# A hybrid encoder block on eight cores: the last threshold search and mask moved beside the attention's latent heads, their masks given to GpSimd, output transposes one step later

## The chip, the cores and the metric

The program runs on all 8 cores of one Trainium2 chip. Each core computes 1024 of the 8192 output rows (two sequences of 4096 rows, four cores for each). Time is the device time in microseconds (us) of the slowest core. A core has five engines that run their own instruction lists in order and wait for each other on semaphores: PE (TensorE, matmuls and transposes), DVE (VectorE), ACT (ScalarE), POOL (GpSimd) and SP (SyncE, which here only issues DMAs). POOL issues DMAs too.

## The reference

```python
h = rmsnorm(x, g_mix)
c_q, c_kv, k_rope, q_d, k_d, v_d, q_idx, k_idx, w_idx = split(h @ w_in)
# A: 8 "latent" heads, chunk-causal softmax attention over all 4096 keys
q  = rmsnorm(c_q) @ w_qb          # 128 plain + 64 rotary dims a head
kv = rmsnorm(c_kv) @ w_kvb        # keys and values of 8 heads
a  = softmax((qn.kn + qr.kr) * scale, allowed) @ v
# B: 8 "sparse" heads over the 256 keys that an indexer picks for each query
score = sum_h w[t,h] * relu(q_idx[t,h] . k_idx[s])      # -inf where not allowed
_, sel = top_k(score, 256)
b  = softmax(q . k[sel] * scale) @ v[sel]
x = x + concat(a, b) @ w_out
x = x + cross_attention(rmsnorm(x), rmsnorm(mem))        # 4 heads, 256 memory rows
x = x + relu(rmsnorm(x) @ w_up)**2 @ w_down
y = rmsnorm(x)
```

## The kernel before

A core's 1024 query rows are 8 slots of 128, spread over the sequence so that slot s sees 512 (s + 1) keys. The program is four stages, each with an instruction list for every engine, and all engines meet between stages:

1. **Query stage** (to about 350 us): projections of the core's own rows.
2. **Key stage** (350 to 1471 us): for all 32 tiles of 128 rows PE makes keys and values, which are written to DRAM. Beside it the indexer's scores of each slot are made, block by block of 512 keys (`z` and `weigh`). When a slot's scores are complete, DVE looks for the threshold that leaves 256 keys: a maximum, a minimum, and then `NBIS` = 18 halvings (`SEARCH`), each a pass that counts the scores over the threshold (`count`) and two small steps (`over`, `next`). Then it compares the scores with the threshold (`mk`), 1024 keys at a time, PE transposes the 0/1 mask, ACT copies it out (`mt`), and SP stores it to `maskT_scr`. The order of the pieces is written by `key_schedule`, which puts a piece of search into the list where its model of DVE's clock lags that of PE. The last slot, 7, gets its scores at the very end of the stage, so that its search and mask stand behind everything else.
3. **Attention stage** (1471 to 1941 us): 16 heads, 8 latent and then 8 sparse, each of `NS` = 22 steps. A step u is `S` and, `LAG` = 3 steps later, `V`. `S`: PE multiplies queries and keys of up to 1024 (key, query) columns into one of two PSUM buffers `pS`, ACT takes the exponential into one of five buffers `PT`, and DVE multiplies by a mask: for latent heads only the diagonal 128 columns of each key tile (`zmT`, L1470), for sparse heads all of them (`maskT`, L1475). `V`: PE multiplies `PT` with the values into three banks `pO`. When a bank is complete, `O` divides it by the sum (DVE, L1486 and L1488), and `T` transposes the result (PE, L1570) and copies it (DVE, L1494). `T` stands one step behind its `O`. The first `V` of a head may not overwrite a bank before the head ahead has divided it. All `T` share one PSUM buffer `px` with a side job, `memory`, in which the 256 memory rows are normalised (`sq`, `xb`), transposed (`mt`), their weights scaled (`fold`) and their keys and values made (`kc`, `vc`). Its items stand at every third step from u = 60.
4. **Rest** (from 1941 us): output projection, cross attention, MLP. For each slot `order` lists the last part of the output projection (`out`), the cross attention's scores (`cs`), values (`cv`), transposed result (`ct`) and projection (`co`), the normalisation (`sq`, `xb`) and its transposes (`turn`). The 8 slots run through this as a pipeline, in which `order += on(i - 2, ...)` means the slot two behind.

The first heads' tensors are loaded at the start of the attention stage, in this order on SP: K, Q, rotary Q and V of head 0, the same for head 1, the masks, and the memory rows. POOL loads `zmT` and the two memory weights of 2 MB each at that moment.

Of the kernel before, what the change touches and what calls it, by code (L numbers as in the profile page):

```python
# [17 lines left out]
D = 2048  # L18
# [82 lines left out]
def key_schedule():  # L101
# [36 lines left out]
    def weigh():  # L138
# [102 lines left out]
def build_program():  # L241
# [88 lines left out]
    with ExitStack() as top:  # L330
# [9 lines left out]

        fixed = Sems(nc, top)
# [91 lines left out]
        with ExitStack() as st:  # L433
# [5 lines left out]
            wq = sbs(st, "wq0", 1, [128, 16, 512], BF16)  # L439
# [62 lines left out]
            wq += sbs(st, "wq", 1, [128, 16, 512], BF16) + [wkVa]  # L502
# [333 lines left out]
        with ExitStack() as st:  # L836
# [17 lines left out]
            KnS = sbs(st, "KnT_st", 2, [128, 2, 512], BF16)  # L854
            KdS = sb(st, "KdT_st", [128, 8, 256], BF16)
# [61 lines left out]
            with nc.Block() as block:  # L917
                @block.sync
                def _(sp):
                    w = Once(sp)  # L920
                    for x in order:
# [20 lines left out]
                        elif kind == "kn" and x[2] % 2 == 1:  # L942
# [3 lines left out]
                            sp.dma_start(out=KnT_scr[:, h - 1:h + 1, g * 512:(g + 1) * 512], in_=KnS[(h // 2) % 2][:]).then_inc(st_kn[(h // 2) % 2].up(16), 16)  # L946
                        elif kind == "proj" and x[2] == 4 and x[1] % 2 == 1:
                            t = x[1]
                            w.wait_ge(kd_T, t + 1)
                            sp.dma_start(out=KdT_scr[:, :, (t - 1) * 128:(t + 1) * 128], in_=KdS[:]).then_inc(st_kd.up(16), 16)  # L950
# [16 lines left out]
                    w.wait_ge(st_m, 16 * SB[NQ])  # L967
# [132 lines left out]
                def _(dve):  # L1100
# [48 lines left out]
                    for x in order:  # L1149
# [63 lines left out]
                        elif kind == "mk":  # L1213
# [5 lines left out]
                            dve.tensor_scalar(out=mask[0][:, 0:128 * nb], in0=sc[s % 2][:, 1024 * c:1024 * c + 128 * nb], scalar1=bs[s % 2][:, 3:4],  # L1219
# [3 lines left out]
                def _(pe):  # L1223
                    w = Once(pe)
                    for n, x in enumerate(order):
# [31 lines left out]
                        elif x in tuse:  # L1257
# [13 lines left out]
                            else:  # L1271
                                m, nb = mpart(x)
                                w.wait_ge(m_done, m + 1)
                                srcs = [mask[0][:, j * 128:(j + 1) * 128] for j in range(nb)]
# [39 lines left out]
        R = [None, None, sb(top, "R2", [128, 8192], BF16), sb(top, "R3", [128, 8192], BF16)]  # L1314
# [4 lines left out]
        with ExitStack() as st:  # L1319
# [9 lines left out]
            xm = sb(st, "xm", [128, D], F32)  # L1329
# [9 lines left out]
            rsum = sbs(st, "rsum", 3, [128, 3], F32)  # L1339
            NS = len(STEPS)  # L1340
            LAG = 3
            (zeros, q_in0, q_in1, r_in0, r_in1, st_m, zm_in, k_in0, k_in1, v_in0, v_in1, z_full, r_done, m_dve, pv_done, n_rec,
             n_done, x_full, o_T, w_g, xm_in, x_sq, x_var, x_rs, x_bf, w_k, w_v, w_fold, m_T, kc_d, vc_d, ones) = sems(
# [719 lines left out]
```

## Time and profile before

| | us |
|---|---|
| two runs before | 3164.89 and 3288.91, median 3226.9 |
| the profiled execution's own time | 3162.26 |
| its span on the slowest core (core 7) | 3160.5 |
| spans of the 8 cores | 3104.7 to 3160.5 |
| PE busy | 2486.6 (79%) |
| DVE busy | 1409.6 (45%) |
| ACT busy | 1192.1 (38%) |
| POOL busy | 863.3 (27%) |

The profile shows one execution on the slowest core. A busy share is an average over stages with different limits, so the stages are read one by one below. An idle time is put down to the instruction that ended it, its releaser. PEclk is the clock that PE was granted, as a share of its full 2.4 GHz.

### The profile page before, as it was taken

The numbers are of one execution on the slowest core, as the hardware profiler recorded it, in microseconds if no ns is written. First come the engines' busy times: TensorE is split into PE (matmuls) and PEld (weight loads), VectorE is DVE, ScalarE is ACT, GpSimd is POOL, SyncE is SP. The second block draws the span as 40 slices with busy tenths as digits, with TensorE's granted clock in tenths as the row PEclk, the third lists the DMA queues.
The fourth block names the chain that finished last, engine by engine and source line by source line (L and its number), as shares of the span: only waits on it lengthen the run. The fifth ranks groups of instructions, "written<-read, shape, count | busy, mean of one in ns | idle before, by whom it ended". The sixth has DMA issues, their size and how long they took to land. (4 is left out here: it accounts for less than half of the span.)

```text
span 3160.5 us, 45957 instructions; the slowest of 8 cores (3104.7 to 3160.5 us)
## 1 busy us (share of the span) xinstructions
PE 2486.6 (79%) x14928; PEld 1219.8 (39%) x14928; DVE 1409.6 (45%) x2708; ACT 1192.1 (38%) x1731; POOL 863.3 (27%) x1568
## 2 busy tenths in 40 slices
PE   1676577788889888701889777877899999999995
PEld 0232233333333333200656554355444444444442
DVE  4323223254576685783242663234243433334334
ACT  1321234455555565501656774033222222222223
POOL 1112232233322222100000000011355555555555
PEclk9886799899999999955999999988999999999998
DMA  9774457877434333104625224501425243342513
GB/s 152 157 142 81 103 120 126 136 139 136 84 67 70 57 63 60 44 13 89 192 88 138 91 99 102 158 4 31 77 54 107 54 92 69 73 88 54 107 27 120
DMA packets 151398, 289.70 MB, mean 92 GB/s; under 512 B 46976, under 2 KB 107776, under 8 KB 140544
## 3 DMA queue, kind: packets, MB, share of 16 engines
q0 software_dynamic: 22848, 129.05, 22.8%
q1 hardware_dynamic: 128320, 157.72, 20.1%
q8 instruction: 128, 2.10, 0.3%
q14 instruction: 102, 0.84, 0.1%
HBM read 360.60 MB, written 55.18 MB: 132 GB/s over the span
## 5 line engine op out<-in xcount | busy, mean ns | idle before, releaser
L1959 PE MATMUL pm<-OT,R 128*128 128x512 bf16 x2048 | 465.1, 381 | 0.0
L1884 DVE TENSOR_TENSOR x<-pm,x 128x512 f32<-128x512 f32 x256 | 176.3, 691 | 546.2 <-PE pm L1965 546.2
L1138 DVE TENSOR_SCALAR_CACHE_REDUCE junkI<-score,bis 128x512 uint8<-128x512 f32 (+7 forms) x144 | 376.2, 2612 | 17.6 <-DVE bis L1134 1.5
L1750 POOL TENSOR_TENSOR x<-et,x 128x512 f32<-128x512 f32 x256 | 341.8, 1336 | 137.7 <-ACT et L1805 137.2
L1244 PE MATMUL pmA<-wkA,xx 128*128 128x512 bf16 (+1 forms) x1536 | 336.6, 375 | 27.4 <-DVE Vd_st L1179 9.0
L1446 ACT ACTIVATE PT<-pS 128x1024 bf16<-128x1024 f32 (+3 forms) x352 | 296.1, 868 | 146.2 <-PE pS L1547 93.5
L1959 PEld LDWEIGHTS pm<-OT,R 128*128 128x128 bf16 x2048 | 201.2, 98 | 243.2 <-issue 4.1
L1083 ACT ACTIVATE relu<-pz 128x1024 bf16<-128x1024 f32 x288 | 276.3, 1027 | 4.2 <-PE pz L1293 3.6
L1805 ACT ACTIVATE et<-pm 128x512 f32<-128x512 f32 x256 | 152.3, 597 | 273.8 <-PE pm L1965 273.8
L1965 PE MATMUL pm<-R,aT 128*128 128x512 bf16 x1024 | 236.3, 385 | 21.0 <-DVE x L1884 21.0
L1965 PE MATMUL pm<-R,kidx 128*128 128x512 bf16 x1024 | 231.5, 379 | 0.0
L1244 PEld LDWEIGHTS pmA<-wkA,xx 128*128 128x128 bf16 x1536 | 149.8, 101 | 201.3 <-issue 72.9
L1543 PE MATMUL pS<-QT,KT 128*128 128x512 bf16 (+3 forms) x768 | 193.9, 329 | 34.2 <-DMA QrP<-Qr_scr 17.1
L1800 ACT ACTIVATE rt<-pm 128x512 f32<-128x512 f32 x128 | 76.4, 597 | 369.6 <-PE pm L1959 369.6
L1563 PE MATMUL pO<-V,PT 128*128 128x129 bf16 x2304 | 192.5, 221 | 28.1 <-DVE Ot L1488 19.9
L1563 PEld LDWEIGHTS pO<-V,PT 128*128 128x128 bf16 x2304 | 157.5, 98 | 86.3 <-issue 32.8
L819 PE MATMUL pmB<-wq,xqT 128*128 128x512 bf16 x512 | 123.6, 400 | 61.6 <-DVE wq L675 61.6
L1965 PEld LDWEIGHTS pm<-R,aT 128*128 128x128 bf16 x1024 | 100.9, 99 | 146.7 <-issue 29.9
L1244 PE MATMUL pmA<-wkVb,xx 128*128 128x512 bf16 x512 | 126.5, 404 | 33.0 <-ACT Vd_st L1064 25.0
L1815 DVE TENSOR_SCALAR R<-R,g_mlp 128x512 bf16<-128x512 bf16 x256 | 149.7, 646 | 0.0
L1965 PEld LDWEIGHTS pm<-R,kidx 128*128 128x128 bf16 x1024 | 100.2, 98 | 120.8
L1244 PE MATMUL pmA<-wkVa,xx 128*128 128x512 bf16 x512 | 122.0, 394 | 19.3 <-DVE KnT_st L1185 19.3
(252 smaller groups left out, 3017.8 us busy)
## 6 DMA issues: line engine op xcount, KB each, us to landing
xaA<-x_all SPq DMA_DIRECT2D x64, 512.0 KB, 6.1
R<-w_up POOLq DMA_DIRECT2D x16, 2048.0 KB, 12.7
R<-w_down POOLq DMA_DIRECT2D x16, 2048.0 KB, 19.2
xx<-xT_all POOLq DMA_DIRECT2D x32, 512.0 KB, 6.7
Vm_scr<-Vm_st SPq DMA_DIRECT2D x16, 516.0 KB, 13.1
Vd_scr<-Vd_st SPq DMA_DIRECT2D x16, 516.0 KB, 15.3
V<-Vm_scr SPq DMA_DIRECT2D x8, 1032.0 KB, 8.5
V<-Vd_scr SPq DMA_DIRECT2D x8, 1032.0 KB, 8.2
```

Source lines behind the costliest of these rows:

```text
L1083: act.activation(out=rl[r % 6][:], in_=pz[r % 2][:], func=AF.Relu).then_inc(r_done.up(), 1)
L1138: op = dve.tensor_scalar(out=jk[:, 0:c1 - c0], in0=sc_[:, c0:c1], scalar1=b[:, 3:4], scalar2=0.0, op0=ALU.is_ge, op1=ALU.add, accum_out=b[ ...
L1244: op = pe.matmul(p_[:, 0:nn], lhsT=xT[t % 2][:, c, :], rhs=wt[:, c, c0:c0 + nn], start=c == 0, stop=c == 15)
L1446: act.activation(out=packed(PT[u % 5], STEPS[i]), in_=pieces(pS[u % 2], STEPS[i]), func=AF.Exp, scale=(192.0 if hh < 8 else 128.0) ** -0.5 ...
L1543: op = pe.matmul(pS[u % 2][:, a * pitch + c0:a * pitch + c1], lhsT=KT[hh % 2][:, ks], rhs=QT[hh % 2][:, qs], start=True, stop=hh >= 8)
L1563: op = pe.matmul(pO[s // 3][:, 129 * (s % 3):129 * (s % 3) + 129], lhsT=P_[:, a, 128 * (s - g):128 * (s - g + 1)], rhs=V[hh % 2][:, kt, :] ...
L1750: pool.tensor_tensor(out=xs_, in0=et[k % 2][:], in1=xs_, op=ALU.add).then_inc(e_add.up(), 1)
L1805: act.activation(out=et[k % 2][:], in_=pm[u % 6][:], func=AF.Copy).then_inc(e_act.up(), 1)
L1815: dve.tensor_scalar(out=wt[:, c, :], in0=wt[:, c, :], scalar1=gml[:, c:c + 1], scalar2=None, op0=ALU.mult).then_inc(w_fold.up(), 1)
L1884: dve.tensor_tensor(out=xs_, in0=pm[u % 6][:], in1=xs_, op=ALU.add).then_inc(added.up(), 1)
L1959: op = pe.matmul(p_[:], lhsT=wt[:, c, fb * 128:(fb + 1) * 128], rhs=hmT[:, c, half * 512:(half + 1) * 512], start=c == 0, stop=c == 15)
L1965: op = pe.matmul(p_[:], lhsT=aT[ch % 2][:, fb, s * 128:(s + 1) * 128], rhs=Wd[1 if ch % 2 == 0 else 3][:, fb, g * 512:(g + 1) * 512], star ...
```

## The change

- `key_schedule` leaves out slot 7's search and mask. The stage ends when slot 6's mask is stored.
- The attention stage takes them over: 20 search groups (maximum; minimum with the start values; 18 halvings) stand at the places 2, 6 and 13 of each head from head 0, and behind them four pieces of mask (`mk`, and `mp`, which transposes into `px` and lets DVE copy straight into `maskT`). Slot 7's scores, and the mask and junk buffers, lie in two tensors `R2`, `R3` that now live through the whole program. Masks of slots 0 to 6 are loaded in seven DMAs instead of one.
- POOL, not DVE, multiplies the latent heads' 176 steps by `zmT`.
- `memory` comes after the mask. Its weights, which lie in `R2` and `R3`, are loaded once the mask is done, and its second 128 rows have a buffer of their own.
- `T` stands two steps behind `O`. At the start of each head but the first, one `S` is issued ahead of its turn, in front of the head's first `V`.
- In the rest stage `ct` and `cs` stand behind `query` and ahead of `co`.

```diff
-                for i, (o, j, c) in enumerate(SEARCH[s]):
+                for i, (o, j, c) in enumerate(SEARCH[s] if s < NQ - 1 else ()):
...
-                for c in range((s + 2) // 2):
+                for c in range((s + 2) // 2) if s < NQ - 1 else ():
...
             for u in range(16 * NS + LAG):
-                order += [("S", u)] if u < 16 * NS else []
+                if u < 16 * NS and not (u > LAG + 1 and (u - 1 - LAG) % NS == 0):
+                    order += [("S", u)]
+                if u + 1 < 16 * NS and u > LAG and (u - LAG) % NS == 0:
+                    order += [("S", u + 1)]
...
-                    if (v - 1) % NS in BANK_STEP and v > 0:
-                        order += [("T", (v - 1) // NS, BANK_STEP[(v - 1) % NS])]
-                if u >= 60 and u % 3 == 0 and memory:
+                    if (v - 2) % NS in BANK_STEP and v > 1:
+                        order += [("T", (v - 2) // NS, BANK_STEP[(v - 2) % NS])]
+                if search and (u - LAG) % NS in (2, 6, 13):
+                    order += search.pop(0)
+                elif not search and last_mask and u % 2 == 0:
+                    order += last_mask.pop(0)
+                elif not last_mask and u % 3 == 0 and memory:
                     order += [memory.pop(0)]
...
-                    pool.dma_start(out=wk_c, in_=wkc).then_inc(w_k.up(16), 16)
-                    pool.dma_start(out=wv_c, in_=wvc).then_inc(w_v.up(16), 16)
...
+                        if kind == "S" and x[1] < 8 * NS:
...
+                            w.wait_ge(r_done, u + 1)
...
+                            pool.tensor_tensor(out=P_[:, :, 0:128], in0=P_[:, :, 0:128], in1=m, op=ALU.mult).then_inc(m_pool.up(), 1)
+                        elif x == ("mp", 3):
...
+                            w.wait_ge(x_full, xuse[x] + 1)
+                            pool.dma_start(out=wk_c, in_=wkc).then_inc(w_k.up(16), 16)
+                            pool.dma_start(out=wv_c, in_=wvc).then_inc(w_v.up(16), 16)
...
-                            w.wait_ge(m_dve, u + 1)
+                            w.wait_ge(*((m_pool, u + 1) if hh < 8 else (m_dve, u + 1 - 8 * NS)))
```

The lists show it as follows. In all of them `x3` is the number of equal instructions in a row.

DVE before, where the key stage passes into the attention stage: `score_98` holds slot 7's scores, and the first row is the last of its 18 counts.

```order
L1138 TENSOR_SCALAR junkI,bis_103<-score_98,bis_103 128x4096
L1143 SCALAR_TENSOR_TENSOR bis_103<-bis_103 128x1
L1145 SCALAR_TENSOR_TENSOR bis_103<-bis_103 128x1
L1219 TENSOR_SCALAR mask_100<-score_98,bis_103 128x1024 x4
L917 UNCONDITIONAL_BRANCH
L1455 UNCONDITIONAL_BRANCH
L1470 TENSOR_TENSOR PT_139<-PT_139,zmT 128x128
```

DVE after, at the same place: `score_96` holds slot 6's scores, `R_8` those of slot 7; the two branches mark the change of stage, and `pO_126` is the first bank of head 0.

```order
L1222 TENSOR_SCALAR R_9<-score_96,bis_10 128x1024 x3
L1222 TENSOR_SCALAR R_9<-score_96,bis_10 128x512
L920 UNCONDITIONAL_BRANCH
L1496 UNCONDITIONAL_BRANCH
L1518 TENSOR_REDUCE bis_11<-R_8 128x1
L1520 TENSOR_REDUCE bis_11<-R_8 128x1
L1522 TENSOR_TENSOR bis_11<-bis_11 128x1
L1524 TENSOR_SCALAR bis_11<-pow_4,bis_11 128x18
L1527 TENSOR_TENSOR R_8<-R_8,xbm 128x512
L1530 TENSOR_SCALAR bis_11<-bis_11 128x1
L1562 RECIPROCAL rsum_135<-pO_126 128x3
L1564 TENSOR_TENSOR Ot_116<-pO_126,rsum_135 128x384
```

Slot 7's search has passed behind the branch, in front of and between the divisions of the heads, and the products with `zmT` have left DVE.

PE before, at the end of head 0 and the start of head 1 (`V_123` and `V_124` are their values, `Ot_126` and `Ot_127` head 0's second and third bank after division):

```order
L1563 MATMUL pO_137<-V_123,PT_139 128x129 x8
L1570 MATMUL px_138<-identb,Ot_126 128x128 x3
L1543 MATMUL pS_133<-QT_116,KT_122 128x512 x2
L1547 MATMUL pS_133<-QrP_118,kropeT 128x512 x2
L1563 MATMUL pO_137<-V_123,PT_140 128x129 x4
L1543 MATMUL pS_134<-QT_116,KT_122 128x512 x2
L1547 MATMUL pS_134<-QrP_118,kropeT 128x512 x2
L1563 MATMUL pO_135<-V_124,PT_141 128x129 x3
L1563 MATMUL pO_136<-V_124,PT_141 128x129 x3
L1563 MATMUL pO_137<-V_124,PT_141 128x129 x2
L1570 MATMUL px_138<-identb,Ot_127 128x128 x2
```

PE after, at the same place (`V_115` is head 1's values, `Ot_118` the third bank of head 0):

```order
L1639 MATMUL pO_128<-V_114,PT_131 128x129 x4
L1646 MATMUL px_129<-identb,Ot_117 128x128 x3
L1619 MATMUL pS_125<-QT_107,KT_113 128x512 x2
L1623 MATMUL pS_125<-QrP_109,kropeT 128x512 x2
L1619 MATMUL pS_124<-QT_107,KT_113 128x512
L1619 MATMUL pS_124<-QT_107,KT_113 128x384
L1623 MATMUL pS_124<-QrP_109,kropeT 128x512
L1623 MATMUL pS_124<-QrP_109,kropeT 128x384
L1639 MATMUL pO_126<-V_115,PT_132 128x129 x3
L1639 MATMUL pO_127<-V_115,PT_132 128x129 x3
L1639 MATMUL pO_128<-V_115,PT_132 128x129 x2
L1639 MATMUL pO_126<-V_115,PT_133 128x129 x3
```

The second bank's transpose has moved behind the last `V` of head 0, the third's (which follows after two more rows) behind the second `V` of head 1, and two `S` stand ahead of head 1's first `V`.

PE in the rest stage before, for one slot (L1930 is `query`, L1910 `ct`, L1950 `co`, L1937 `cs`, L1906 `turn`):

```order
L1910 MATMUL ptD_171<-identb,Oc_tok 128x128 x4
L1906 MATMUL ptD_172<-identb,kropeT 128x128 x8
L1906 MATMUL ptD_171<-identb,kropeT 128x128 x8
L1930 MATMUL pm_169<-hTD,R_113 128x128 x64
L1950 MATMUL pm_170<-R_114,OcT 128x512 x4
L1950 MATMUL pm_165<-R_114,OcT 128x512 x4
L1950 MATMUL pm_166<-R_114,OcT 128x512 x4
L1950 MATMUL pm_167<-R_114,OcT 128x512 x4
L1937 MATMUL pm_168<-QcT,KcT 128x128 x4
```

PE after, for one slot (L2011 is `query`, L1991 `ct`, L2018 `cs`, L2031 `co`, L1987 `turn`):

```order
L1987 MATMUL ptD_162<-identb,kropeT 128x128 x8
L1987 MATMUL ptD_163<-identb,kropeT 128x128 x8
L2011 MATMUL pm_160<-hTD,R_8 128x128 x64
L1991 MATMUL ptD_162<-identb,Oc_tok 128x128 x4
L2018 MATMUL pm_161<-QcT,KcT 128x128 x4
L2018 MATMUL pm_156<-QcT,KcT 128x128 x4
L2031 MATMUL pm_157<-R_9,OcT 128x512 x4
```

`ct` has passed behind `query`, and `cs` ahead of `co`.

## Rows read from the trace of the kernel before

**Rows 1.** Stages: start:end, length; busy us PE, PEld, DVE, ACT, POOL; PEclk, DMA share, GB/s.

```profile
1350.00:1471.00 121.00, 4.05 (x32) 3.10 (x32) 97.65 (x82) 4.69 (x5) 0.00 (x0) 0.50 0.06 14
1471.00:1500.00 29.00, 8.67 (x26) 3.19 (x27) 0.90 (x4) 5.27 (x5) 3.51 (x6) 0.56 0.95 198
1500.00:1752.00 252.00, 217.71 (x2099) 151.20 (x2097) 83.63 (x291) 154.88 (x180) 2.21 (x4) 0.98 0.43 133
1752.00:1941.00 189.00, 145.24 (x1588) 104.59 (x1588) 122.61 (x247) 140.89 (x172) 0.00 (x0) 1.00 0.23 88
2053.00:2240.00 187.00, 133.94 (x1188) 96.28 (x1189) 74.54 (x145) 59.49 (x72) 22.22 (x20) 0.82 0.18 33
```

**Rows 2.** DVE's costliest group from 1346.9 to 1452 us: slot 7's counts.

```profile
L1138 DVE TENSOR_SCALAR_CACHE_REDUCE junkI<-score,bis 128x4096 uint8<-128x4096 f32 x18 | 80.6, 4479 | 2.2 <-DVE bis L1134 0.2
```

**Rows 3.** PE's waits from 1500 to 1752 us: total, times, longest.

```profile
PE px L1570 <- DVE Ot L1488: 14.9, 15, 1.7
PE pS L1543 <- ACT PT L1446: 8.6, 4, 6.4
PE pO L1563 <- DVE Ot L1488: 6.2, 7, 1.0
```

**Rows 4.** PE's waits from 1752 to 1941 us.

```profile
PE px L1570 <- DVE Ot L1488: 23.1, 17, 1.6
PE pO L1563 <- DVE Ot L1488: 13.8, 8, 1.7
```

**Rows 5.** ACT's waits in one sparse head, 1799.4 to 1823.2 us.

```profile
ACT PT L1446 <- PE pS L1543: 5.2, 4, 1.7
```

**Rows 6.** Timeline: the last mask copies of slots 6 and 7, the next stage's start.

```profile
1351.68 0.60 ACT L1097 ACTIVATE mTst<-ptrA 128x512 bf16<-128x512 bf16 x1 [2.71 <-DMA maskT_scr<-mTst]
...
1467.36 1.02 ACT L1097 ACTIVATE mTst<-ptrA 128x1024 bf16<-128x1024 bf16 x1 [2.73 <-DMA maskT_scr<-mTst]
1471.14 1.84 POOL L1422 MEMSET QrP<- 128x1024 bf16 x2 [163.92 <-POOLq L917]
...
1498.47 1.03 PE L1563 MATMUL pO<-V,PT 128*128 128x129 bf16 x8 [7.49 <-DMA V<-Vm_scr]
```

**Rows 7.** DMA issues, 1380 to 1530 us: KB each, median us to landing.

```profile
V<-Vm_scr SPq DMA_DIRECT2D x3, 1032.0 KB, 24.6
...
R<-wkc POOLq DMA_DIRECT2D x1, 2048.0 KB, 29.6
```

**Rows 8.** DMA issues, 1530 to 1660 us.

```profile
V<-Vm_scr SPq DMA_DIRECT2D x4, 1032.0 KB, 8.3
```

**Rows 9.** POOL's products of two tensors over the whole span, by shape.

```profile
L327 POOL TENSOR_TENSOR kd_tok<-ropetmpD 128x64 bf16<-128x64 f32 x64 | 20.4, 319 | 9.7 <-POOL ropetmpD L322 0.9
...
L991 POOL TENSOR_TENSOR dgR<-ident,wrow 128x512 bf16<-128x512 bf16 x8 | 8.4, 1053 | 0.0
```

**Rows 10.** Timeline: POOL beside a count of slot 6 on DVE.

```profile
1306.07 3.95 DVE L1138 TENSOR_SCALAR_CACHE_REDUCE junkI<-score,bis 128x3584 uint8<-128x3584 f32 x1
...
1306.63 0.32 POOL L327 TENSOR_TENSOR kd_tok<-ropetmpD 128x64 bf16<-128x64 f32 x1
```

**Rows 11.** Timeline, rest stage: POOL's small power (L1731), DVE around it.

```profile
2133.81 1.29 DVE L1848 TENSOR_SCALAR kropeT<-x,stxD 128x2048 bf16<-128x2048 f32 x1
2134.00 1.50 POOL L1731 TENSOR_TENSOR stxD<-stxD,mhalf 128x1 f32<-128x1 f32 x1 [3.30 <-DVE stxD L1837]
...
2136.23 0.68 DVE L1860 COPY hTD<-ptD 128x1024 bf16<-128x1024 bf16 x1
```

**Rows 12.** Groups of the side job, 1500 to 1752 us.

```profile
L1511 DVE TENSOR_SCALAR R<-R,g_mem 128x512 bf16<-128x512 bf16 x32 | 9.1, 348 | 0.0
...
L1583 PE MATMUL px<-memT,R 128*128 128x256 bf16 x64 | 7.6, 272 | 0.6 <-DVE OT L1494 0.6
...
L1589 PE MATMUL px<-R,memT 128*128 128x512 bf16 x32 | 7.2, 379 | 0.0
```

**Rows 13.** PE's longest wait from 2053 to 2240 us.

```profile
PE ptD L1910 <- DVE Oc_tok L1870: 35.5, 8, 7.1
```

More of the change, by code:

```diff
@@ L338, in build_program @@
         kidx = sb(top, "kidx", [128, S], BF16)
+        R = [None, None, sb(top, "R2", [128, 8192], BF16), sb(top, "R3", [128, 8192], BF16)]
+        jk = R[3][:, 0:2048].bitcast(U8)
+        mask = R[3][:, 2048:3072]
+        bs = sbs(top, "bis", 2, [128, 9 + NBIS], F32)
         fixed = Sems(nc, top)
@@ L1218, in _ @@
                                 w.wait_ge(t_full, tuse[mkey[m - 1]] + 1)
-                            dve.tensor_scalar(out=mask[0][:, 0:128 * nb], in0=sc[s % 2][:, 1024 * c:1024 * c + 128 * nb], scalar1=bs[s % 2][:, 3:4],
+                            dve.tensor_scalar(out=mask[:, 0:128 * nb], in0=sc[s % 2][:, 1024 * c:1024 * c + 128 * nb], scalar1=bs[s % 2][:, 3:4],
                                               scalar2=None, op0=ALU.is_ge).then_inc(m_done.up(), 1)
@@ L1273, in _ @@
                                 w.wait_ge(m_done, m + 1)
-                                srcs = [mask[0][:, j * 128:(j + 1) * 128] for j in range(nb)]
+                                srcs = [mask[:, j * 128:(j + 1) * 128] for j in range(nb)]
                             for j, src in enumerate(srcs):
@@ L1365, in build_program @@
             memory += [("fold", i) for i in range(8)] + [("kc", h) for h in range(4)] + [("vc", m) for m in range(2)]
+            srch = SEARCH[NQ - 1]
+            cuts = [n for n, x in enumerate(srch) if x[0] in ("max", "min", "count")] + [len(srch)]
+            search = [[("search", i) for i in range(a, b)] for a, b in zip(cuts, cuts[1:])]
+            last_mask = [[("mk", 0)]] + [[("mp", c), ("mk", c + 1)] for c in range(3)] + [[("mp", 3)]]
             order = []
             for u in range(16 * NS + LAG):
-                order += [("S", u)] if u < 16 * NS else []
+                if u < 16 * NS and not (u > LAG + 1 and (u - 1 - LAG) % NS == 0):
+                    order += [("S", u)]
+                if u + 1 < 16 * NS and u > LAG and (u - LAG) % NS == 0:
+                    order += [("S", u + 1)]
                 if u >= LAG:
@@ L1424, in _ @@
                     pool.dma_start(out=zmT_t[:], in_=zmT).then_inc(zm_in.up(16), 16)
-                    pool.dma_start(out=wk_c, in_=wkc).then_inc(w_k.up(16), 16)
-                    pool.dma_start(out=wv_c, in_=wvc).then_inc(w_v.up(16), 16)
-                    for i in range(2):
-                        w.wait_ge(x_var, i + 1)
-                        pool.tensor_tensor(out=stx[:, i, 2:3], in0=stx[:, i, 1:2], in1=mhalf[:], op=ALU.pow).then_inc(x_rs.up(), 1)
-                    w.wait_ge(x_full, xuse["kc", 3] + 1)
@@ L1457, in _ @@
                     w = Once(dve)
-                    w.wait_ge(zm_in, 16)
+                    b_, steps, n = bs[(NQ - 1) % 2], 0, S
                     for x in order:
                         kind = x[0]
-                        if kind == "S":
+                        if kind == "S" and x[1] >= 8 * NS:
                             u = x[1]
-                            hh, step = u // NS, STEPS[u % NS]
-                            g, kts, n, pitch = step
+                            g, kts, ncol, pitch = step = STEPS[u % NS]
@@ L1499, in _ @@
                             w.wait_ge(x_rs, i + 1)
-                            dve.tensor_scalar(out=xbm[:], in0=xm[:], scalar1=stx[:, i, 2:3], scalar2=None, op0=ALU.mult).then_inc(x_bf.up(), 1)
+                            dve.tensor_scalar(out=xbm[:], in0=xm[i], scalar1=stx[:, i, 2:3], scalar2=None, op0=ALU.mult).then_inc(x_bf.up(), 1)
                         elif kind == "mt":
@@ L1570, in _ @@
                                 op = pe.transpose(out=pt[:, j, :], in_=Ot[b][:, j, :], identity=identb[:])
+                            op.then_inc(x_full.up(), 1)
+                        elif kind == "mp":
+                            w.wait_ge(m_done, x[1] + 1)
+                            for j in range(8):
+                                op = pe.transpose(out=pt[:, j, :], in_=mask[:, j * 128:(j + 1) * 128], identity=identb[:])
                             op.then_inc(x_full.up(), 1)
```

126 lines of the change are left out of this document (90 added, 36 removed).

## The prediction

> **What bounds the kernel now.** I read the busy times by stage first, because a share over the whole span mixes limits. In [rows 1] the reader is to see five stretches around the change. From 1350 to 1471 us PE works 4.05 us of 121 and DVE 97.65: the chip waits for slot 7's search, 18 counts of 4.48 us [rows 2] and what lies around them. From 1471 to 1500 PE has 8.67 of 29 us while the DMA engines are 95% busy: head 0 waits for its tensors. From 1500 to 1752, the latent heads, PE is the bound: 217.7 of 252 us. From 1752 to 1941, the sparse heads, PE (145.2) and ACT (140.9 of 189) are nearly level and neither is full. From 2053 to 2240 PE works 133.9 of 187 us at a clock of 0.82. Then I read who ended PE's idle time in the middle stretches. In the latent heads it is 14.9 us for `T` on the division, 6.2 us for a head's first `V` on the same division, and 8.6 us for ACT, 6.4 of them in one wait [rows 3]. In the sparse heads it is 23.1 and 13.8 us for the division [rows 4]. Those waits starve ACT too: 5.2 us in one head of 23.8 [rows 5].
>
> **Part 1, the search leaves the end of the key stage.** ACT's last mask copy of slot 6 ends at 1351.68 + 0.60 = 1352.3, that of slot 7 at 1467.36 + 1.02 = 1468.4; the next stage's first instruction comes at 1471.1, 2.8 us later [rows 6]. That 2.8 stays, and PE's 32 instructions of the stretch [rows 1] are slot 7's 32 transposes, so that nothing else is left to end late. Term: **-116.1 us**.
>
> **Part 2, the start of the attention stage.** The first `V` runs at 1498.5, 27.3 us after the stage begins, released by its values' DMA [rows 6]. That DMA lands after 24.6 us [rows 7], and after 8.3 us when little else moves [rows 8]. The two weights of 2 MB on POOL's queue [rows 7] now come 150 steps later. The engines moved 198 GB/s [rows 1]; K, Q, rotary Q and V of head 0 (2.4 MB by their shapes) and `zmT` (1 MB), 3.6 million bytes, take 18 us at that rate, and the first issues cost some 1 or 2 us more. Term: **-8 us**; bounds 0 (the queue's own pace) and -15 (the 8.3 us).
>
> **Part 3, the latent heads.** *DVE.* 20 groups of search at 97.65 / 20 = 4.9 us of work each [rows 1], three a head, are 15 us in a head of 25. From place 13 to the next division at step 19 there are six steps of about 1.15 us (217.7 us less the side job's 14.8, by 176 steps): 6.9 us against 4.9. From place 2 to step 11 there are nine of the wider steps, over 10 us, against two groups, 9.8. That is close; a division that comes 1 us late costs 1 us a head, 8 in all, and is in the bounds.
>
> *POOL.* A product costs it 0.319 us for 64 columns and 1.053 for 512 [rows 9], so 1.64 ns for each column more: 0.42 us for 128, 0.63 for 256. A head needs 16 x 0.42 + 4 x 0.63 + 2 x 1.05 = 11.3 us of 25. Between the end of `S` and its `V` PE has three steps, 3.45 us; exponential (154.9 / 180 = 0.86), product (0.42) and some 0.5 for handing over are 1.8, so 1.6 us are left. So I cost the product at nothing, under the cover of `LAG`. In its list POOL also waits for the mask transposes before it issues the weights, and for DVE's variance ahead of the two powers; both find their releaser done or one step away, and a step of delay fits into the 1.6.
>
> *Does DVE's count stop POOL?* Beside a count that began at 1306.07 POOL's product took 0.32 us [rows 10], its mean [rows 9]; beside a scaling of 1.29 us POOL's power took 1.50 us and ended 0.4 us after it [rows 11]. So some DVE instructions stop POOL and the count does not. The Trainium skill, page "SBUF — State Buffer", section "SBUF: two separate sides", states that DVE and GpSimd share one pair of SBUF ports as an exclusive lock, held for a whole instruction by a DVE instruction in a two-port mode or with two SBUF inputs. Its page "VectorE: DVE Perf Modes", section "The perf-mode tier table", puts an f32 `tensor_scalar` from SBUF into such a mode. By that rule the counts would hold POOL off, which is rival A; the trace agrees with the lock but not with the count having it, since 4096 columns in 4.48 us are 1.09 ns each [rows 2].
>
> *PE.* The waits for `T` average 1.0 us and reach 1.7 [rows 3]; one more `S` and `V`, 1.15 us, now stands before each, and no mask product stands ahead of the division on DVE. I leave 2 of 14.9. The wait of the first `V` is under 1.0 us and gets an `S` of about 0.9 us ahead of it: I leave 1 of 6.2. The 6.4 us are ACT held in its square by the second memory rows, which now have a buffer and come early: I leave 1 of 8.6. That is 25.7 gained. The side job's products, 7.6 + 7.2 = 14.8 us [rows 12], go to the sparse heads. The mask's 32 transposes come in: 4.05 us at half clock [rows 1], 2 at full. Term: -25.7 - 14.8 + 2 = **-39 us** (rounded); bounds -28 (half of the division's waits stay, transposes 4) and -47 (all 34 idle us go).
>
> **Part 4, the sparse heads.** ACT's four starved times in a head, 5.2 us, come from two `T` and the head's start. `T` behind one more step frees the first; at the start the new list has two `V` and a `T` without an `S` between, so I keep one wait of 1.7 us, the longest of [rows 5]. Gain: 3.5 x 8 = 28. Against it the side job now stands in heads 8 and 9. PE's 14.8 us come in pieces of 2 and 4 us, and PE has no slack there: 13. The scaling's 9.1 us on DVE [rows 12], which is busy 122.6 of 189 us and now has these products in its way, cost 3. The weights are asked for some 27 steps, 31 us, ahead of the first scaling; the first of them took 29.6 us in a crowd [rows 7], so I add nothing, and up to 10 in the bound. Term: -28 + 16 = **-12 us**; bounds +8 (half the gain, 22 of cost) and -26 (work hidden).
>
> **Part 5, the rest stage.** PE waits 35.5 us for `ct`, 4.4 for each slot [rows 13]. But `query`, which now stands ahead of it, needs the copy of `hT` that DVE makes directly behind the same division, ending at 2136.23 + 0.68 = 2136.9 [rows 11]. So PE waits for that instead and gains about 1 us a slot; then `cs`, in front of `co`, waits for ACT's copy of the query and takes the 1 us back. Only the last slots, which have no `query`, gain. Term: **-2 us**; bounds +6 and -8.
>
> **Sum.** 116.1 + 8 + 39 + 12 + 2 = 177. The profiled execution took 3162.3 us beside its span of 3160.5, which is close to the faster of the two runs shown (3164.9) and 2% under their median. 3162.3 - 177 = **2985 us**.
>
> **Rivals.**
> *A. The counts lock POOL out.* A product that comes as a count starts waits 4.48 us, 1.6 are covered, 20 counts: 20 x 2.9 = 58, so 3043. For it: [rows 11]. Against: [rows 10], if a row of slot 6 speaks for all.
> *B. The waits change their name.* The division is late behind the search, the sparse heads stay as they are or lose to the side job, and the first `V` is not earlier: terms 0, -28, +8 and +6 beside the -116.1, so 3032. For it: Part 5 shows how a wait passes to the next instruction, and DVE's places 2 to 11 are tight.
> *C. More is hidden.* All the good bounds: 116 + 15 + 47 + 26 + 8 = 212, so 2950. For it: PE's idle time in the latent heads is all named and all addressed.
> *D. Slower: POOL paces the latent heads.* If a product with its handing over takes more than a step, PE runs at POOL's pace. The gains, 177 us over 176 steps, are used up at 1.0 us more than a step, a turn of 2.15 us; at 2.5 it is 176 x 1.35 = 238 lost, 3223. Against it: 1.05 us for four times the columns [rows 9]. For it: no row shows POOL on these tiles.
> *E. It doesn't shorten the key stage,* because something that the search hid ends as late. Against: PE's 32 instructions. It would give some 3100.
>
> **How the numbers follow.** Forecast 0.64, A 0.06, B 0.14, C 0.12, D 0.02, E 0.02. The range reaches from C to A, 2950 to 3045, and holds all but D, E and the outer tails. A measurement of this kernel tells 2%, 63 us, from no change: all but D and E lie beyond that, so faster 0.96, same 0.02, slower 0.02.
>
> **What would show it.** In the new profile: the attention stage beginning some 2.8 us after slot 6's last copy; first `V` about 19 us later; no wait of PE's `V` on POOL, and POOL's 128-column product near 0.42 us beside counts and without; `T` without waits; heads of 25 and 20.4 us, with two longer ones, 8 and 9; in the rest stage the wait of `ct` replaced by one of `turn` or `query`. Most wrong would make it: products over 1.5 us, divisions held up by counts, or a `fold` that waits for its weights.

## The result, and the profile after

The changed kernel took 3002.1 us in the median of 12 runs, the one before 3192.7 in the median of 10 on the same chip. These medians include executions in which part of the chip ran at a lower clock; the ratio, 0.9464 with a 95% interval of 0.9432 to 0.9497, leaves them out. The profiled execution has a span of 3001.9 us (before 3160.5). The prediction was 2985, in a range of 2950 to 3045.

Since a kernel's eight cores differ by some 60 us, I give stage lengths as means over the cores, each worked out from the core's own records: to POOL's first MEMSET of the attention stage, from there to the first `V`, to the last division of head 7, to that of head 15, and to the end.

| stage | before | after | change | forecast |
|---|---|---|---|---|
| to the attention stage | 1453.4 | 1339.3 | -114.1 | -116.1 |
| its start, to the first `V` | 23.8 | 17.9 | -5.9 | -8 |
| latent heads | 253.9 | 212.7 | -41.2 | -39 |
| sparse heads | 187.7 | 180.1 | -7.6 | -12 |
| rest stage | 1217.9 | 1228.0 | **+10.1** | **-2** |
| span | 3136.7 | 2977.9 | -158.8 | -177 |

The stretches after, on core 3 (start:end, length; busy us of PE, PEld, DVE, ACT, POOL; PEclk, DMA share, GB/s), answer to [rows 1]:

```profile
1359.00:1377.50 18.50, 5.32 (x21) 2.02 (x22) 9.24 (x4) 4.14 (x4) 3.29 (x6) 0.60 0.88 243
1377.50:1580.00 202.50, 194.60 (x1953) 136.62 (x1951) 119.18 (x159) 148.19 (x174) 92.84 (x174) 0.99 0.45 141
1580.00:1772.00 192.00, 166.73 (x1776) 119.58 (x1774) 135.39 (x294) 148.59 (x180) 4.82 (x7) 1.00 0.39 114
...
1883.00:2070.00 187.00, 131.48 (x1157) 96.59 (x1156) 70.10 (x136) 58.68 (x71) 20.46 (x19) 0.81 0.16 30
```

In the latent heads PE is now busy 96% of the time, and POOL, which did 2.2 us there, does 92.8. In the rest stage nothing improved: 131.5 busy us of 187, against 133.9.

The stage's start (timeline; in brackets idle time and what ended it) answers to [rows 6]:

```profile
1356.43 0.60 ACT L1100 ACTIVATE R<-ptrA 128x512 bf16<-128x512 bf16 x1 [2.71 <-DMA maskT_scr<-R]
1359.37 1.84 POOL L1446 MEMSET QrP<- 128x1024 bf16 x2 [47.28 <-POOLq L920]
...
1371.06 1.01 PE L1619 MATMUL pS<-QT,KT 128*128 128x512 bf16 x2 [16.50 <-DMA QrP<-Qr_scr]
...
1377.24 0.62 PE L1639 MATMUL pO<-V,PT 128*128 128x129 bf16 x8
```

Slot 6's last copy ends at 1357.0 and the stage begins 2.3 us later; the search is gone from the key stage. The first `V` comes 17.9 us after that, and it is now the rotary queries' DMA that ends the wait.

PE's waits in the latent heads (1377 to 1580 us), to [rows 3]; total, times, longest:

```profile
PE px L1651 <- DVE R L1545: 3.0, 1, 3.0
PE pS L1619 <- ACT PT L1487: 2.0, 2, 1.4
PE px L1651 <- DVE OT L1570: 0.7, 1, 0.7
```

and in the sparse heads (1580 to 1772 us), to [rows 4]:

```profile
PE px L1646 <- DVE Ot L1564: 10.3, 16, 1.2
PE pS L1619 <- ACT PT L1487: 4.9, 14, 0.4
PE pO L1639 <- DVE Ot L1564: 4.8, 8, 1.4
```

The waits for the division are gone from the latent heads, and no `V` waits for POOL. One new wait stands there: the mask's transposes (L1651) wait 3.0 us, once, for its first piece. In the sparse heads 15.1 of 36.9 us are left. The heads, by the last division of each: 25.0 us for heads 1 to 5 (28.0 in quiet heads of before), 32.7 and 30.6 for heads 6 and 7, 23.0 and 34.6 for heads 8 and 9, 20.8 for heads 10 to 14 (23.8 to 24.1 before).

POOL's products, grouped by shape (x count | busy us, mean ns | idle before), answer to [rows 9], and the counts to [rows 2]:

```profile
L1459 POOL TENSOR_TENSOR PT<-PT,zmT 128x128 bf16<-128x128 bf16 x128 | 55.6, 435 | 100.7 <-ACT PT L1487 100.3
L1459 POOL TENSOR_TENSOR PT<-PT,zmT 128x256 bf16<-128x256 bf16 x32 | 21.5, 672 | 19.5 <-ACT PT L1487 19.1
L1459 POOL TENSOR_TENSOR PT<-PT,zmT 128x512 bf16<-128x512 bf16 x16 | 18.1, 1153 | 6.9 <-ACT PT L1487 6.9
```

Forecast were 0.42, 0.63 and 1.05 us. The line of the counts (ns: shortest, median, longest; first and last start) shows them as long as before:

```profile
L1533 DVE TENSOR_SCALAR_CACHE_REDUCE R<-R,bis x18: 4469/4471/4481, 1392.1 to 1534.7; 128x4096 uint8<-128x4096 f32 x18
```

The rest stage, PE's waits from 1883 to 2070 us, to [rows 13]:

```profile
PE ptD L1987 <- DVE kropeT L1929: 34.7, 13, 5.2
PE ptD L1987 <- DVE hTD L1941: 9.0, 6, 2.9
PE pm L2018 <- ACT QcT L1870: 4.5, 7, 0.8
```

The 35.5 us for `ct` are gone, and these three, 48.2 us, have grown: turns that wait for a scaling (L1929; 8.6 us of it stood there before) or for the copy of `hT`, and `cs` for ACT's copy of the query. PE's waits of the whole stretch sum to 55.5 us, against 53.9 before.

### The profile page after: what moved, and what is told of

It is laid out like the page before. It is cut to its first block and busy times, and to the rows that moved or that the text cites. A ratio compares the mean times of both kernels' runs of the same rounds, so it can differ in the third digit from the quotient of the medians.

```text
span 3001.9 us, 45945 instructions; the slowest of 8 cores (2941.3 to 3001.9 us)
## 1 busy us (share of the span) xinstructions
PE 2487.8 (83%) x14928; PEld 1221.6 (41%) x14928; DVE 1360.2 (45%) x2540; ACT 1188.9 (40%) x1727; POOL 958.5 (32%) x1744
## 3 DMA queue, kind: packets, MB, share of 16 engines
q0 software_dynamic: 22848, 129.05, 24.1%
## 5 line engine op out<-in xcount | busy, mean ns | idle before, releaser
L825 PE MATMUL pmB<-R,xqT 128*128 128x512 bf16 x512 | 124.8, 403 | 62.1 <-DVE R L681 62.1
L1141 DVE TENSOR_SCALAR_CACHE_REDUCE R<-score,bis 128x512 uint8<-128x512 f32 (+3 forms) x72 | 168.9, 2346 | 8.9 <-DVE bis L1137 0.8
L2046 PEld LDWEIGHTS pm<-R,aT 128*128 128x128 bf16 x1024 | 101.3, 99 | 146.0 <-issue 30.2
## 6 DMA issues: line engine op xcount, KB each, us to landing
Vd_scr<-Vd_st SPq DMA_DIRECT2D x16, 516.0 KB, 14.8
```

The lines of the kernel that those rows point to most:

```text
L1141: op = dve.tensor_scalar(out=jk[:, 0:c1 - c0], in0=sc_[:, c0:c1], scalar1=b[:, 3:4], scalar2=0.0, op0=ALU.is_ge, op1=ALU.add, accum_out=b[ ...
L2046: op = pe.matmul(p_[:], lhsT=aT[ch % 2][:, fb, s * 128:(s + 1) * 128], rhs=Wd[1 if ch % 2 == 0 else 3][:, fb, g * 512:(g + 1) * 512], star ...
```

## Experiments

Twelve kernels, each the changed one with one edit except where said. They ran on other chips than the first result: before took 3142.5, 3157.4 and 3140.1 us (median) beside the three groups of four, so they are compared by ratio to it and by stage lengths. A ratio can't tell 7 us (0.2%); the stage lengths can. Heads agree between cores mostly within 1 us. In the rest stage most cores lie within 4 us of the median core, some further (up to 11.5 us in rest_back), so for it the median core stands (before 1217.9, changed 1228.8). The six kernels below that keep the changed kernel's order there take 1226.7 to 1229.4 on all three chips, so the chip is not what moves this stage.

| kernel | ratio, 95% interval | latent | sparse | rest |
|---|---|---|---|---|
| changed | 0.9464, 0.9432 to 0.9497 | 212.7 | 180.1 | 1228.8 |
| rest_back | 0.9478, 0.9431 to 0.9525 | 212.4 | 180.1 | 1221.3 |
| ct_back | 0.9505, 0.9462 to 0.9547 | 212.8 | 180.1 | 1228.9 |
| cs_back | 0.9472, 0.9425 to 0.9519 | 212.8 | 180.0 | 1225.4 |
| turn_one | 0.9610, 0.9559 to 0.9660 | 217.6 | 204.4 | 1227.8 |
| mask_dve | 0.9590, 0.9546 to 0.9634 | 258.4 | 180.1 | 1227.3 |
| few_counts | 0.9471, 0.9405 to 0.9538 | 208.1 | 180.1 | 1226.7 |
| turn_three | 0.9453, 0.9413 to 0.9494 | 215.3 | 181.4 | 1227.6 |
| rest_new | 0.9460, 0.9423 to 0.9497 | 212.3 | 180.1 | 1215.4 |
| rest_free | 0.9358, 0.9330 to 0.9387 | 212.1 | 180.0 | 1177.1 |
| best | 0.9321, 0.9296 to 0.9345 | 209.5 | 180.3 | 1175.8 |
| s_one | 0.9507, 0.9476 to 0.9539 | 209.7 | 183.4 | 1227.1 |
| pool_pad | 0.9509, 0.9461 to 0.9556 | 213.8 | 180.1 | 1229.4 |

**The rest stage: is it the order?**

```diff
 # rest_back: both moves; ct_back: the first alone; cs_back: the second alone
+order += on(i - 2, ("ct", i - 2))
 order += on(i - 3, ("turn", 8 + i - 3, 0), ("turn", 8 + i - 3, 1))
 order += on(i - 1, ("query", i - 1))
...
-order += on(i - 2, ("ct", i - 2))
-order += on(i - 1, ("cs", i - 1, 0), ("cs", i - 1, 1))
 order += on(i - 2, *[("co", i - 2, g) for g in range(4)], ("sq", 8 + i - 2))
+order += on(i - 1, ("cs", i - 1, 0), ("cs", i - 1, 1))
```

rest_back. 

> The changed kernel with the rest stage's order of before: `ct` again ahead of the turns of slot i-3, `cs` again behind `co`. What is asked: the changed kernel's rest stage (from the load of g_cross to the end) takes 1226 us in the mean of the cores where it took 1216 before; does the new order cost these 10 us? Theory 1, the chain of a slot: `co` stands at the head of a chain (add, ACT's square, variance, power, scaling, turn) that the next slots wait for, and the new order puts two turns, `query` and `cs` ahead of it. Then the stage returns to about 1216 us and the kernel comes to about 2992 us, 10 below the changed kernel's 3002. Theory 2, something that the attention stage leaves behind (a weight that lands later, since the stage before is now shorter): the order does nothing to it, the stage stays at 1226 and the kernel at 3002. Theory 3, the forecast of the prediction, that the new order is worth 2 us: 3004.

ct_back. 

> The changed kernel with `ct` alone put back ahead of the turns of slot i-3; `cs` stays ahead of `co`. Of theory 1's 10 us in the rest stage: if the place of `ct` carries them (it now stands behind two turns and `query`, some 7 us of PE's work at the stage's clock), the stage falls to about 1218 us and the kernel to 2994. If `cs` ahead of `co` carries them (it waits for ACT's copy of the query, and `co` stands behind it), the stage stays within 3 us of 1226. By theory 2 nothing changes.

cs_back. 

> The changed kernel with `cs` alone put back behind `co`; `ct` stays behind `query`. If `cs` ahead of `co` carries the 10 us, the stage falls to about 1218 us and the kernel to 2994; if the place of `ct` carries them, the stage stays within 3 us of 1226. If both places are needed, this run and the one with `ct` alone give some 5 us each. By theory 2 nothing changes.

(The expectations count the stage from the load of g_cross, some 2 us after the division from which the table counts.) With both moves undone the stage falls by 7.5 us in the median core, to 3.4 above before; two of its cores ran at a clock of 0.92 and stand at 1232, the other six at 1217 to 1222. So theory 1 holds for most of it, 7.5 of 10.9 us between the medians, and theory 2 is out as its cause. Putting back `cs` alone gives 3.4 us, `ct` alone none: with `cs` still ahead of `co`, PE waits for `ct` again (40.5 us), and for ACT's copy (5.9). Its waits in ct_back, 1860 to 2047 us:

```profile
PE ptD L1991 <- DVE Oc_tok L1951: 40.5, 8, 7.1
PE ptD L1987 <- DVE kropeT L1929: 7.6, 6, 4.1
PE pm L2018 <- ACT QcT L1870: 5.9, 7, 0.8
```

**A third and a fourth order of the rest stage.** rest_new and rest_free, of one slot:

```diff
 # changed:   out, sq(i) | xb(8+i-3) | cv | turn(i-1) | turn(8+i-3) | query | ct | cs | co, sq(8+i-2) | xb(i)
-# before:    out, sq(i) | xb(8+i-3) | cv | turn(i-1) | ct | turn(8+i-3) | query | co, sq(8+i-2) | cs | xb(i)
+# rest_new:  out | cv | turn(i-1) | ct | query | sq(i) | xb(8+i-3) | turn(8+i-3) | co, sq(8+i-2) | cs | xb(i)
+# rest_free: out | cv | turn(i-1) | ct | xb(8+i-3) | query | turn(8+i-3) | sq(i) | co | xb(i) | cs | sq(8+i-2)
```

> The changed kernel with a third order of the rest stage: right behind `out` of slot i come `cv` and `ct` of slot i-2 and the turns of slot i-1 around them, then `query`; the square and variance of slot i, the scaling and the turns of slot i-3's second normalisation only behind those; `co` and `cs` as before the change. In the order of before the division of `cv` stands in DVE's list behind the variance of slot i, which waits for ACT's square, and behind a scaling; in one slot it is ready to run at 1908.6 us and runs at 1913.4. Theory 1: the division is free of them, PE's wait for `ct` (33.4 us in 7 slots) goes in most part, and other waits (a turn for its scaling) take back a third: the stage falls from 1228 us to about 1200, 20 below both orders. Theory 2, the chain through square, variance and scaling sets a slot's period whatever the order: the stage lies between 1216 and 1228.

The stage came to 1215.4 us: 13 below the changed order, 2.5 below before, so theory 1's 1200 fell, and the number came out near theory 2's. The wait for `ct` did go, and passed on to the turns, which wait for the scaling (core 4, 1780 to 2010 us):

```profile
PE ptD L1988 <- DVE kropeT L1930: 29.8, 8, 4.6
PE pm L2026 <- ACT PTD L1877: 7.0, 3, 3.1
PE ptD L1992 <- ACT hTD L1865: 6.1, 7, 0.9
```

Whether that scaling is late by the chain's length or by its place in DVE's list was open; the timeline spoke for the place (its power was done, a variance that waits for ACT's square stood ahead of it).

> The changed kernel with a fourth order of the rest stage. In the third order PE waited 29.8 us for the scaling of the second normalisation (slot i-3) ahead of its turns: in DVE's list it stood behind the variance of slot i, which waits for ACT's square, though its own power was long done. Here the scaling of slot i-3 stands right behind `ct`, its turns behind `query`, the square of slot i behind them; at the end of a slot come `co`, the scaling of slot i, `cs`, and then the square of slot i-2. Theory 1, the waits came from places in lists, not from the chain's length: with both scalings in front of the variances, a slot comes near PE's own work (15 to 16 us against a period of 20.9) and the rest stage falls from 1215 us in the third order to some 1185 to 1195. Theory 2, the chain of square, variance, power and scaling is itself as long as the period: within 5 us of 1215.

The place it was, in the main, and with more gain than theory 1 gave. Both scalings ahead of the variances bring the stage to 1177.1 us, 52 below the changed order and 41 below before; a slot's period, from one copy of `OcT` to the next, falls from 22.1 us (154.9 / 7; before 146.7 / 7 = 21.0) to 15.4 (107.9 / 7). The stretch of these seven periods in the changed kernel (core 3) and in rest_free (core 2), and rest_free's waits from 1810 to 1997 us:

```profile
1914.00:2069.40 155.40, 110.30 (x957) 78.54 (x956) 63.10 (x123) 49.19 (x60) 18.69 (x15) 0.82 0.15 28
```
```profile
1880.00:1988.00 108.00, 93.91 (x981) 66.86 (x987) 59.27 (x121) 49.14 (x60) 9.54 (x16) 0.97 0.21 40
```
```profile
PE ptD L1993 <- DVE Oc_tok L1953: 9.9, 7, 3.0
PE ptD L1989 <- DVE kropeT L1931: 6.4, 3, 3.2
```

Of the 47.4 us, 31.0 are idle time of PE (45.1 to 14.1) and 16.4 its busy time, at a higher granted clock. The chain became shorter too: where the scaling no longer runs beside POOL's power, the power takes 0.55 us instead of 1.50 (shortest, median, longest in ns; the changed kernel, then rest_free):

```profile
L1812 POOL TENSOR_TENSOR stxD<-stxD,mhalf x16: 547/1500/1657, 1884.9 to 2076.9; 128x1 f32<-128x1 f32 x16
```
```profile
L1814 POOL TENSOR_TENSOR stxD<-stxD,mhalf x16: 547/548/567, 1861.7 to 2003.4; 128x1 f32<-128x1 f32 x16
```

With two powers a slot that is at most 1.9 of the 6.7 us by which the period fell.

**What does the search cost beside the heads, and what made it cheap?**

```diff
 # mask_dve: the loop on POOL goes, the same product stands in DVE's list
-pool.tensor_tensor(out=P_[:, :, 0:128], in0=P_[:, :, 0:128], in1=m, op=ALU.mult).then_inc(m_pool.up(), 1)
+dve.tensor_tensor(out=P_[:, :, 0:128], in0=P_[:, :, 0:128], in1=m, op=ALU.mult).then_inc(m_pool.up(), 1)
 # few_counts
-op = dve.tensor_scalar(out=jk, in0=sc_, ...
+op = dve.tensor_scalar(out=jk[:, 0:256], in0=sc_[:, 0:256], ...
 # pool_pad: ahead of each product on POOL
+pool.memset(padP[u % 6][:], 0.0)   # 128x512 bf16
```

> The changed kernel with the latent heads' mask products on DVE again, beside the search. Theory 1, the move to POOL is what makes the search free: on DVE a product that comes while a group of the search runs (20 groups of 4.9 us) waits for it in DVE's list, the three steps between S and V cover some 2 us of that, and each group costs PE about 3 us: the latent heads grow by 60, from 213 us to about 273, and the kernel is about 3060 us on a chip where the changed one takes 3002. Theory 2, DVE has room (83.6 us of its work of before and 97.65 of the search are 181 in 213) and five buffers of PT hold the steps apart: the latent heads stay within 6 us of 213.

The latent heads grew by 45.7 us, 2.3 for each group of the search: theory 1, with a price somewhat lower than its 3. Head 7, the one latent head without a group of the search, grew by 0.7 us only (31.3 for 30.6). PE's largest wait from 1350 to 1590 us is the one that theory 1 names, `V` on a product in DVE's list:

```profile
PE pO L1640 <- DVE PT L1502: 33.3, 15, 2.8
```

> The changed kernel in which each of slot 7's 18 counts looks at 256 of its 4096 columns, so that slot 7's threshold, and with it its mask, is another; every instruction and wait stands as it was, and a count takes some 0.4 us instead of 4.48. It prices the search beside the latent heads. Theory 1, as in the prediction (divisions and products have cover): the latent heads stay within 3 us of 212.7. Theory 2, a division or the transposed output's copy is late behind a count in some heads, 1 us a head: they fall by 6 to 8 us. Theory 3, the counts hold POOL off as DVE's scalings do: POOL's 128-column product falls below its 0.435 us and the heads fall by more than 10.

Heads 0 to 5 and 7 to 15 took the same time to 0.1 us as with full counts. Only head 6 fell, from 32.7 to 28.2: there the mask's first piece stands right behind the last count, and its transposes wait for it. So the counts, 4.47 us each with their 4096 columns and 0.47 with 256, cost nothing where divisions and products pass between them, against theories 2 and 3, and 4.5 us at their end, which theory 1's 3 us do not hold. POOL's product is the same:

```profile
L1459 POOL TENSOR_TENSOR PT<-PT,zmT 128x128 bf16<-128x128 bf16 x128 | 55.8, 436 | 98.7 <-ACT PT L1487 98.2
```

> The changed kernel with a write of 512 columns on POOL (about 0.5 us, from 0.95 for 1024) ahead of each of its 176 mask products, behind the same wait for the exponential. It tests the prediction's cover: 1.6 us between the end of a product and the V that reads it. Theory 1, the cover is as large as that, and POOL, with 23 us of work in a head of 25, still keeps pace: the latent heads stay within 3 us of 212.7. Theory 2, POOL paces the heads from here: it is late at the heads' wide products (1.15 us and the write, where two follow each other), and a head grows by 1 us or more, the sum by 8 to 20. Theory 3, the cover is already used up: 0.5 us a step, 80 us.

With 0.52 us more ahead of each product the latent heads grew by 1.1 us, and heads 1 to 5 kept their 25.0: theory 1. POOL is then busy some 23.6 of 25 us in a head (16, 4 and 2 products of 0.97, 1.19 and 1.68 us with the write), and `V` waited for it 0.2 us in all:

```profile
PE pO L1641 <- POOL PT L1461: 0.2, 1, 0.2
```

**The reordered steps of a head.**

```diff
 # turn_one: T one step behind the division; turn_three: three
-if (v - 2) % NS in BANK_STEP and v > 1:
+if (v - 1) % NS in BANK_STEP and v > 0:
 # s_one: S in its own place
-if u < 16 * NS and not (u > LAG + 1 and (u - 1 - LAG) % NS == 0):
+if u < 16 * NS:
     order += [("S", u)]
-if u + 1 < 16 * NS and u > LAG and (u - LAG) % NS == 0:
-    order += [("S", u + 1)]
```

> The changed kernel with the transposes `T` one step behind the division again, all else as changed (S still pulled ahead at a head's start). Theory 1, by the prediction's terms for `T` (14.9 us of waits in the latent heads, 23.1 in the sparse ones, most of them gone in the changed kernel): the waits come back, about 0.9 us for 16 of them in each kind of head, so the latent heads are 11 to 13 us longer, the sparse heads 11 to 15, and the kernel comes to about 3026 us. Theory 2, in the latent heads it was the move of the mask products off DVE that let the divisions come in time, and only the sparse heads lose: about 3014. Theory 3, the waits only pass to the next instruction: within 4 us of 3002.

The latent heads lost 4.9 us, the sparse ones 24.3: theory 2 in its kind, with the sparse heads at twice its price. A sparse head returns from 20.8 to 23.6 us, nearly the 23.8 of before. PE's waits for `T` there are 2.5 times those of the changed kernel, those for ACT twice (1580 to 1800 us); the last row is its wait for `T` in the latent heads (1377 to 1590 us), 4.5 us where before had 14.9 [rows 3]:

```profile
PE px L1646 <- DVE Ot L1564: 25.3, 18, 2.0
PE pS L1619 <- ACT PT L1487: 9.7, 22, 0.7
...
PE px L1646 <- DVE Ot L1564: 4.5, 8, 1.8
```

> The changed kernel with the transposes `T` three steps behind the division instead of two. In the changed kernel's sparse heads PE still waits 10.3 us for the division ahead of T, 16 times, and 4.8 us ahead of a head's first V. Theory 1: the third step frees the T, the first V keeps its wait: the sparse heads fall by 6 to 10 us, from 180.1 to about 172, and the latent heads (no such wait left) don't move: 2994 us where the changed kernel takes 3002. Theory 2, the wait passes to the V behind, which needs a product that DVE makes in the same list: within 2 us. Theory 3: T of the second and third bank now stand among the first steps of the next head, whose output copies push DVE's products back: 4 to 8 us longer.

The plain sparse heads gained 0.5 us each (20.3), but head 9 lost 4.7 and heads 6 and 7 lost 3.0, so that the attention is 3.9 us longer. These are the heads in which the mask and the memory job share a PSUM tile with `T`; that this is the cause is argued, no run separates it. The sum is near theory 3's 4 to 8 us, the place is not the one that it named.

> The changed kernel in which a head's first steps keep their order of before: no S is pulled ahead of a head's first V. Theory 1, by the prediction's waits of the first V for the division (6.2 us in the latent heads, 13.8 in the sparse ones, of which 4.8 are left in the changed kernel): the sparse heads grow by 6 to 9 us from 180.1, the latent heads by up to 5 from 212.7. Theory 2, with the division no longer late this pull does nothing: within 2 us in both.

Both theories missed: the sparse heads grew by 3.3 us, but the latent heads fell by 3.0 (0.2 in each, 1.6 in head 6). The pulled `S` pays in one kind of head and costs as much in the other.

**The version that the runs point to.**

```diff
 # best: rest_free, and
-last_mask = [[("mk", 0)]] + ...
+last_mask = [[("mk", 0)], [], []] + ...
```

> The fourth order of the rest stage and one thing more: two empty places between the first piece of slot 7's mask and its transposes, because PE waited 3.0 us for that mask in head 6, behind the last group of the search, and head 6 fell by 4.5 us when the counts were short. Theory 1: head 6 falls from 32.7 us to about 29.5, the latent heads from 212.7 to about 209.5, all else as in the run with the fourth order alone. Theory 2: the mask comes at the same time and something else in head 6 or 7 waits in its place: within 1 us.

Head 6 fell to 27.8 us and head 7 rose from 30.6 to 32.5 in the mean, 30.2 to 36.6 by core; the latent heads are 2.6 us shorter than in rest_free. So theory 1's 209.5 was met by two misses that cancel. On the core with 36.6 (core 6, 1528 to 1580 us) PE waits for the DMA of the next head's queries, a wait that the list of the changed kernel above does not have; why it lands later is not shown:

```profile
PE pS L1619 <- DMA QT<-Qd_scr: 4.5, 1, 4.5
```

With 0.9321 (0.9296 to 0.9345) it beats both kernels; its interval overlaps that of rest_free, so that the last 2.6 us rest on the heads' times alone, and head 7's differ between the cores by more than that.

## Why the prediction came out as it did

The time lies 17 us over the forecast and inside the range; of the 18 us that the means miss (158.8 of 177), 12 belong to one step.

**Part 1** held: 114.1 us of 116.1. The forecast was made on one core; the start of the attention stage differs by 45 us between the cores of before and by 50 after, so only their mean shows it.

**Part 2** held in kind. The first `V` came 17.9 us after the start, where 19 was said. The gain is 5.9 us and not 8, since core 7, on which I read 27.3, was one of four such cores; the other four stood at 20 to 21.

**Part 3** held in its sum, -41.2 for -39, in part by luck, and not in its split. Quiet heads went from 28.0 to 25.0, 24 us in eight, where I had 18 for the two waits on the division (12.9 and 5.2). The side job had made heads 2 to 5 (30.6, 39.4, 31.9 and 38.6 us) 28.5 us longer than quiet ones, where I had 22.4 (14.8 of products, 7.6 of ACT's wait). Against these, heads 6 and 7 now take 13.3 us more than quiet ones, for the mask and the side job's first items, where I had 2: the mask's 32 transposes took 2.6 us, but I had no row for the 3.0 us that PE waits for the first piece, nor for the items that come in head 7.

I had put most of the quiet heads' gain down to `T`; turn_one shows that its second step is worth 4.9 us here. The pulled `S`, for which I counted 5 us, costs 3.0. What is left, some 22 us, would go to the products' move to POOL, and turn_one's 4.5 us of waits for `T` speak for that; but no run makes that move without the search. With the search it is worth 45.7 us (mask_dve), and in head 7, which has none, 0.7. So the second step and the move may each free the same waits, and how they share the 24 us is not shown. Of the 8 us that I feared for divisions late behind the search, none was lost before head 6.

**POOL** did as costed: 0.435, 0.672 and 1.153 us beside the counts, and 0.436 when these were short. Rival A is out. The Trainium skill's rule on the shared ports (page "SBUF — State Buffer", section "SBUF: two separate sides") is not contradicted by this: the tier that its page "VectorE: DVE Perf Modes", section "The perf-mode tier table", gives the plain instruction is not that of this counting form. The form took 4.47 us for 4096 columns, 1.09 ns each, and POOL ran on beside it, so the prediction was wrong to read the lock out of the plain form's tier. Rival D is out too: pool_pad put 0.52 us on every product and lost 1.1 us in 212.7.

**Part 4** came out at -7.6 for -12. The side job cost what was said, 2.2 + 13.8 = 16.0 us in heads 8 and 9. The gain was 3.0 us a head instead of 3.5: 10.3 us of waits for `T` are left, 16 of up to 1.2 us, which I had taken as freed by the second step; turn_three's third step freed another 0.5 us in each plain head.

**Part 5 is the step that failed**: +10.1 us for -2, outside its bound of +6. I said that PE would gain about 1 us a slot at `query`, and that `cs` in front of `co` would take that 1 us back. Two slots show what it left out. From the scaling's start on DVE (2133.81 in [rows 11]), before:

```profile
2138.82 4.39 PE L1930 MATMUL pm<-hTD,R 128*128 128x128 bf16 x64
...
2143.05 3.62 PE L1950 MATMUL pm<-R,OcT 128*128 128x512 bf16 x16
```

and after, from the same scaling (first row):

```profile
1926.64 1.29 DVE L1929 TENSOR_SCALAR kropeT<-x,stxD 128x2048 bf16<-128x2048 f32 x1
...
1930.70 5.17 PE L2011 MATMUL pm<-hTD,R 128*128 128x128 bf16 x64
...
1936.71 0.61 PE L2018 MATMUL pm<-QcT,KcT 128*128 128x128 bf16 x8 [0.62 <-ACT QcT L1870]
1937.15 3.62 PE L2031 MATMUL pm<-R,OcT 128*128 128x512 bf16 x16
```

`query` does start earlier, 4.06 us behind the scaling instead of 5.01, the gain that was forecast. But from its start to `co` there are now 6.45 us instead of 4.23: `query` itself is 0.8 longer, at a lower granted clock, then come `ct`, the wait for ACT's copy (0.62) and `cs`. So `co` starts 10.51 us behind the scaling instead of 9.24. The other slots agree: in the means over the cores `co` comes 0.9 to 2.1 us later in each of the first six slots and 0.2 in the last two, 9.7 us in all, beside the stage's 10.1. I had followed PE's list to `co` and stopped; `co` feeds the add, ACT's square, the variance and, behind these in DVE's list, the next slot's scaling, for which the turns then wait (34.7 us, 13 times). rest_back shows that the order is the cause of most of it, cs_back and ct_back that neither move alone accounts for it, and rest_free that the waits come in the main from the scalings' places and not from the chain's length. What makes the last 3.4 us between rest_back and before stays open; the cores scatter by more.

Rival B (the waits change their name) was right about one stage, the rest stage, and wrong about the attention. C and E did not come.

## What to carry to other kernels

An engine's list is a queue for every chain that passes through it: before moving a step on the engine that waits, follow its result through the other engines back to that engine, and ask what stands ahead of it in each list. Here a wait that only went from one name to another (35.5 us for `ct`, 34.7 and 29.8 for a turn) told that a producer's place was wrong: against before, moving the producer (a ready scaling ahead of a variance that isn't) gave 41 us, where the move of the consumers had lost 10. Long work on an engine was nearly free beside others once the short work that paces them went to an idle engine: shortening the 18 counts by 4.0 us each, 72 in all, gave 4.5.

## What the runs showed of the hardware

TensorE's granted clock followed the waits of the rest stage. In the stretch of one `query` it was 0.84 before and 0.70 after:

```profile
2138.80:2143.00 4.20, 4.20 (x67) 4.20 (x65) 0.69 (x1) 0.50 (x1) 0.00 (x0) 0.84 0.01 4
```
```profile
1930.70:1935.70 5.00, 5.00 (x66) 5.00 (x65) 0.69 (x1) 0.00 (x0) 0.00 (x0) 0.70 0.02 3
```

that is, for part of it at the lower of the two levels (1.2 GHz) instead of the upper (2.4). Ahead of it PE had waited in both: 4.96 us, then 2.4 of work, before; 3.75 and 0.80, with 1.8 of work, after. With most waits gone, in rest_free, the seven periods of the slots ran at 0.97, against 0.82 in the changed kernel, with PE busy 93.9 us instead of 110.3 for much the same work (981 and 957 records): by that some 16 of the 47 us are the clock's.
